# An encoder layer with two request groups: the small tile's mixing moves to the first phase, its feed-forward to the last

## The edit

The sample tile becomes tile 0. Its mixing runs alone in phase 0, prompt tile 0's mixing runs alone in phase 1, and feed-forward parts begin with phase 2, which holds that of prompt tile 0 beside the mixing of prompt tile 1. The sample tile's residual rows are stored to HBM after its mixing (spill) and read back in a late phase; its normed, transposed rows wait in a buffer of their own (ffnS). In phase 17 each weight block of prompt tile 15's feed-forward is also multiplied with the sample tile's 64 columns (sample_up) or its padded 128 columns of h (sample_down), in banks that the mixing part uses otherwise. The order of the weight conversions is changed to that in which the sample tile reads them, the first loads of feed-forward weights are placed at slot 46 of phase 1 or later in SyncE's order, and the staging of the caches and of the bias tables is moved.

```diff
--- before.py
+++ after.py
@@ -39,23 +39,22 @@
 def tiles_of(NSEQ, SEQ, NS, DSEQ):
 
     NT = SEQ // 512
-    tiles = []
+    tiles = [dict(kind="s", s=0, t=0, nb=1, nr=NS * DSEQ, ntok=NS * DSEQ, nseg=NS, L=DSEQ, last=True, row0=0,
+                  woff=512, vblk=[4])]
     for s in range(NSEQ):
         for t in range(NT):
             tiles.append(dict(kind="p", s=s, t=t, nb=4, nr=128, ntok=512, nseg=1, L=512, last=(t == NT - 1),
                               row0=s * SEQ + t * 512, woff=(t % 2) * 512, vblk=[(4 * t + b) % 8 for b in range(4)]))
-    tiles.append(dict(kind="s", s=0, t=0, nb=1, nr=NS * DSEQ, ntok=NS * DSEQ, nseg=NS, L=DSEQ, last=True, row0=0,
-                      woff=512, vblk=[4]))
     return tiles
 
 
-def casts_of(late_k):
+def casts_of():
 
 
     gu = [(g, i) for i in range(NF // 2) for g in "gu"]
-    order = [("in", i) for i in (0, 2, 1, 3, 4, 5, 6, 7)] + [("v", 0), ("v", 1)] + [("out", i) for i in range(4)]
-    ks, dn = [("k", 0), ("k", 1)], [("dn", half, i) for half in range(2) for i in range(6)]
-    return order + (gu + dn + ks if late_k else gu[:16] + ks + gu[16:] + dn)
+    dn = [("dn", half, i) for half in range(2) for i in range(6)]
+    return ([("in", i) for i in (4, 5, 6, 7)] + [(w, half) for w in "vk" for half in range(2)] +
+            [("in", i) for i in (0, 2, 1, 3)] + [("out", i) for i in range(4)] + gu + dn)
 
 
 def cast_slots(n):
...
@@ -241,15 +243,14 @@
         mpos[key] = now
         mn[mlast] += 1
 
-    xload_at = {}
     for p in range(J + 2):
         for s in range(NSLOTS):
             now += 1
-            if p >= 2 and s < tiles[p - 2]["nb"]:
+            if p >= 3 and s < tiles[p - 2]["nb"]:
                 xturn["n3", p - 2, s] = len(xturn)
-            if p < J and 5 <= s < 5 + tiles[p]["nb"]:
-                xload_at[p, s - 5] = now
-            if 1 <= p <= J:
+            if (p, s) == (J + 1, 4):
+                xturn["n3", 0, 0] = len(xturn)
+            if 2 <= p <= J:
                 j, ck = p - 1, chunk(p - 1, s)
                 if ck[0] in "gu":
                     take_f((ck[0], j, ck[1]), s % 4)
@@ -261,7 +262,7 @@
                             take_f(("d", j, ck[1], b), b)
                     if ck[2] % 2 == 0:
                         i = ck[2] // 2
-                        f_loads.append([(j, "dn", ck[1], i), 10 * j + 5 * ck[1] + i + 1 if i < 5 else
+                        f_loads.append([(j, "dn", ck[1], i), 10 * (j - 1) + 5 * ck[1] + i + 1 if i < 5 else
                                         ("d", j, ck[1], tiles[j]["nb"] - 1), now + (1 if i < 5 else 0)])
             for step in mix(p, s):
                 nbank = 3 if tiles[p]["kind"] == "p" else 2
@@ -287,23 +288,21 @@
                     for half in range(4):
                         m_loads.append([(p, "out", half), ("o", p, tiles[p]["nb"] - 1, 1)])
     xorder = list(xturn)
-    casts = casts_of(SEQ >= 1536)
+    casts = casts_of()
     cast_no = {key: i for i, key in enumerate(casts)}
     cast_at = cast_slots(len(casts))
-    castpos = lambda key: NSLOTS * cast_at[cast_no[key]][0] + cast_at[cast_no[key]][1] + 9
+    castpos = lambda key: max(NSLOTS * cast_at[cast_no[key]][0] + cast_at[cast_no[key]][1] + 9, NSLOTS + 46)
     fslot = {l[0]: i for i, l in enumerate(f_loads)}
     mslot = {l[0]: i for i, l in enumerate(m_loads)}
 
-    order = [(max(f_loads[i - NFW][2] if i >= NFW else 0, castpos(f_loads[i][0][1:]) if f_loads[i][0][0] == 0 else 0), 1,
+    order = [(max(f_loads[i - NFW][2] if i >= NFW else 0, castpos(f_loads[i][0][1:]) if f_loads[i][0][0] == 1 else 0), 1,
               i, ("f", i)) for i in range(len(f_loads))]
     order += [(mpos[m_loads[i - NMW][1]] if i >= NMW else 0, 0, i, ("m", i)) for i in range(len(m_loads))]
-    order += [(xload_at[1, b] - NSLOTS // 2, -1, b, ("x", b)) for b in range(tiles[1]["nb"])]
-    slot0 = xload_at[J - 1, 0] - 5
-    order += [(slot0 + 5, -2, 0, ("state",))]
+    order += [(17, -2, 0, ("state",))] + [(40 + 2 * b, -1, b, ("x", b)) for b in range(tiles[1]["nb"])]
     for sq in range(NS):
         for half in range(2):
-            order += [(slot0 + (28 + 7 * (sq - 1) + half if sq else 10), 2, half, ("ck", sq, half)),
-                      (slot0 + (31 + 7 * (sq - 1) + half if sq else 10), 3, half, ("cv", sq, half))]
+            order += [(28 + 7 * (sq - 1) + half if sq else 23, 2, half, ("ck", sq, half)),
+                      (31 + 7 * (sq - 1) + half if sq else 24, 3, half, ("cv", sq, half))]
     order = [o[3] for o in sorted(order, key=lambda o: o[:3])]
 
     with ExitStack() as es:
...
@@ -415,10 +417,19 @@
                 if r == 32:
                     sp.wait_ge(u_clr, 1)
                 sp.dma_start(out=rows[r:r + w.shape[0], :], in_=w).then_inc(u_rows, 16)
-            for b in range(4):
-                sp.dma_start(out=X[:, 0, b, :], in_=xp[b * 128:(b + 1) * 128, :]).then_inc(s_x0[b], 16)
+            sp.dma_start(out=X[0:NS * DSEQ, 0, 0, :], in_=xs).then_inc(s_x0[0], 16)
             sp.wait_ge(u_ext, 2)
             sp.dma_start(out=ext, in_=E8[:, 0:400]).then_inc(s_ext, 16)
+
+        def bias_tables(g):
+
+            g.wait_ge(s_ext, 16)
+            g.dma_start(out=biasT[:], in_=bass.AP(tensor=ext.tensor, offset=1, ap=[[1, 128], [400, 8], [1, 256]])
+                        ).then_inc(s_bias, 16)
+            g.wait_ge(u_clear, 1)
+            for s in range(4):
+                g.dma_start(out=biasN[16 * s:16 * s + 16, :, 48 - 16 * s:64 - 16 * s],
+                            in_=bass.AP(tensor=ext.tensor, offset=113, ap=[[1, 16], [400, 8], [1, 16]])).then_inc(s_bias, 16)
 
         def setup_gpsimd(g):
             for n in range(4):
@@ -432,7 +443,10 @@
                             base=-127, channel_multiplier=1).then_inc(u_id, 1)
             g.memset(cst[:, 40:41], -0.5).then_inc(u_half, 1)
             g.memset(cst[:, 41:42], 0.5).then_inc(u_half, 1)
+            g.memset(biasN[:], NEG).then_inc(u_clear, 1)
             for n in range(4, NCAST):
+                if n == 6:
+                    bias_tables(g)
                 cast(g, n)
...
@@ -523,11 +538,15 @@
                 return ya[0:T["nr"], b, :]
             return upre[0:T["nr"], b, 3:515] if T["kind"] == "p" else ya[0:T["nr"], 3, :]
 
-        xpar = (J - 1) % 2
-        cstK = lambda half: X[:, xpar, 1 + half, :].rearrange("p (c f) -> p c f", c=2)
-        cstV = lambda half: X[:, xpar, 3, :].rearrange("p (c f) -> p c f", c=2) if half == 0 else ya[:, 1:3, :]
-
-
+        staged = lambda i: hT[:, 4 * i:4 * i + 4, :].rearrange("p a c -> p (a c)").bitcast(F32).rearrange("p (c f) -> p c f", c=2)
+        cstK = lambda half: staged(half)
+        cstV = lambda half: staged(2 + half)
+
+        xS = ahead[0:NS * DSEQ, 0, :]
+        hS = tmp[:, 1, :, :].rearrange("p k c -> p (k c)").bitcast(BF16)[:, 0:NF * 128].rearrange("p (k c) -> p k c", c=128)
+        tS = lambda f: tmp[:, 0, 2 + f % 2, 0:NS * DSEQ]
+        SS3S, T3S, R3S = 76, 77, 78
+        psS = lambda which, f: (psM[f % 2], (psM[2], psO)[f % 2])[which == "u"]
 
         CV = lambda sg: 12 * (sg % 2)
         HV = lambda sg: 24 + 4 * (sg % 2)
...
                     i = pe.transpose(out=bf8(t)[:, k, 0:nr], in_=xsb[0:nr, q, k * 128:(k + 1) * 128],
                                      identity=ident[0:nr, 0:nr])
                 i.then_inc(m_filled[t], 1)
+
+            def sample_up(which, f, wv):
+
+                if which == "g" and f == 0:
+                    wait_taken(pe, ("t2", 0, 0))
+                    for t in range(3):
+                        pe.wait_ge(m_taken[t], mn[t])
+                    pe.wait_ge(d_fin, GRP[J])
+                if which == "g" and f >= 2:
+                    pe.wait_ge(d_sh, f - 1)
+                for k in range(8):
+                    i = pe.matmul(psS(which, f)[:, 0:NS * DSEQ], lhsT=wv[:, f % 2, k, :], rhs=ffnS[:, k, 0:NS * DSEQ],
+                                  start=(k == 0), stop=(k == 7))
+                i.then_inc(p_sg if which == "g" else p_su, 1)
+
+            def sample_down(half, c, wv):
+                if half == 0:
+                    pe.wait_ge(d_sh, 2 * c + 2)
+                if half == 0 and c == 0:
+                    pe.wait_ge(d_sg, NF)
+                for kf in (2 * c, 2 * c + 1):
+                    i = pe.matmul(psM[half][:], lhsT=hS[:, kf, :], rhs=wv[:, kf % 4, :], start=(kf == 0), stop=(kf == NF - 1))
+                if c == 10:
+                    i.then_inc(p_sd, 1)
 
             def feed_forward(j, s):
                 T = tiles[j]
@@ -606,6 +651,8 @@
                     if f % 2 == 0:
                         f_loaded(j, ck[0], f // 2)
                     wv = fw[:, fslot[j, ck[0], f // 2] % NFW, :].rearrange("p (k a c) -> p a k c", k=8, a=2)
+                    if j == J - 1:
+                        sample_up(ck[0], f, wv)
                     t = f_free((ck[0], j, f))
                     for k in range(8):
```

(136 more changed lines are left out.)

54 lines of the change are left out of this document (22 added, 32 removed).

## What the kernel has to compute

```python
def layer(x, conv_buf, h0, attend, norm_mix, w_in, conv_w, conv_b, ..., norm_ffn, w_gate, w_up, w_down):
    xn = rms_norm(x, norm_mix)
    proj = xn @ w_in                                  # 1024 x 2560
    u, g, q, k, v = jnp.split(proj, splits, axis=-1)  # 512 columns each
    uc, conv_new = causal_conv(u, conv_buf, conv_w, conv_b)
    h, h_last = rg_lru(uc, h0, lru_wa, lru_ba, lru_wx, lru_bx, lru_lambda)
    y_lru = jax.nn.gelu(g) * h
    y_att = attend(q, k, v)      # prompt: own chunk of 64 and 8 before; sample: 512 cached rows and its own 16
    mix = jnp.concatenate([rms_norm(y_lru, norm_lru_out), rms_norm(y_att, norm_attn_out)], axis=-1) @ w_out
    x = x + mix
    xn = rms_norm(x, norm_ffn)
    x = x + (jax.nn.silu(xn @ w_gate) * (xn @ w_up)) @ w_down   # 1024 x 2816, 1024 x 2816, 2816 x 1024
    return x, conv_new, h_last, k, v

# reference(): the same layer, once for x_prompt (32 x 2048 x 1024, no history) and once for
# x_sample (32 x 16 x 1024, with state_conv, state_lru, cache_k, cache_v), then rms_norm(., norm_final)
```

## The kernel as it stood

| what | value |
|---|---|
| time, median of 3 runs | 3340.33 us (3339.88 to 3792.74) |
| profiled execution, its own time | 3337.59 us |
| its span, slowest core | 3336.1 us (cores: 3321.1 to 3336.1) |
| TensorE busy | 3099.3 us, 93% |
| VectorE / ScalarE / GpSimd busy | 48% / 44% / 26% |
| mean granted TensorE clock | 0.972 to 0.975 |
| bytes moved by DMA | 569.44 MB, 171 GB/s |
| phase 0: last projection with the first eight weight blocks begins | 93.08 us |
| phase 0: SyncE issues the first load of a feed-forward block, then that of v | 130.07 us, 130.54 us |
| last matmul ends | 3319 us |
| TensorE busy from 224 to 424 us | 189.00 of 200 us, DMA share 0.99 |
| TensorE busy from 424 to 3089 us | 2631.45 of 2665 us, DMA share 0.53 |

### Its profile

One profiled execution on the slowest core, in us unless ns is written; L12 is line 12 of the kernel. 1 busy time (PEld: TensorE's weight loads), 2 busy tenths in 40 slices (PEclk: granted clock), 3 DMA queues, 4 the chain that ended last, 5 costly groups with the idle time before them and its releaser, 6 DMA issues.

```text
span 3336.1 us, 58668 instructions; the slowest of 8 cores (3321.1 to 3336.1 us)
## 1 busy us (share of the span) xinstructions
PE 3099.3 (93%) x18298; PEld 1532.7 (46%) x18298; DVE 1615.6 (48%) x2422; ACT 1464.2 (44%) x2671; POOL 853.0 (26%) x1467
## 2 busy tenths in 40 slices
PE   4269999999999999999999999999999999999984
PEld 1134545444444545444454545445454544445442
DVE  3236354544646455544646455553645455453432
ACT  3226345263625536263534526263534626363331
POOL 4233123141223213141222213131322313132121
PEclk8689999999999999999999999999999999999995
DMA  9999964555556364554546364555646365454946
GB/s 141 137 155 192 188 205 126 185 183 169 168 158 196 118 213 135 169 190 152 190 150 201 118 206 149 168 177 155 197 143 206 126 190 167 158 183 124 272 148 216
DMA packets 199192, 569.44 MB, mean 171 GB/s; under 512 B 23592, under 2 KB 62064, under 8 KB 198896
## 3 DMA queue, kind: packets, MB, share of 16 engines
q1 hardware_dynamic: 124928, 436.84, 43.8%
q0 software_dynamic: 72656, 128.03, 15.8%
q10 hardware_dynamic: 1312, 0.81, 0.1%
HBM read 549.29 MB, written 68.24 MB: 185 GB/s over the span
## 4 chain that ended last, share of the span: by engine, by line
PE 86%; DMA 4%; another core or an unknown queue 3%; issue 2%; DVE 1%; ACT 1%; POOL 1%; SPq 0%; DVEq 0%; ACTq 0%; POOLq 0%
PE psF L611 36%; PE psF L627 17%; PE psM L645 12%; PE psM L764 7%; PE psM L657 4%; PE psM L695 3%; DMA fw<-wsc 2%; PE psM L594 2%; PE psO L723 2%; PE psM L699 1%; DMA wsc<-w_in 1%; PE psM L666 1%; DVE X L1144 1%; DMA mw<-wsc 1%
## 5 line engine op out<-in xcount | busy, mean ns | idle before, releaser
L611 PE MATMUL psF<-ffnT,fw 128*128 128x512 bf16 (+1 forms) x5984 | 1318.5, 371 | 25.8 <-DMA fw<-wsc 20.0
L611 PEld LDWEIGHTS psF<-ffnT,fw 128*128 128x128 bf16 x5984 | 563.2, 99 | 651.0 <-issue 35.3
L627 PE MATMUL psF<-fw,hT 128*128 128x512 bf16 (+1 forms) x2860 | 662.1, 383 | 14.8 <-DMA fw<-wsc 13.8
L645 PE MATMUL psM<-actT,mw 128*128 128x512 bf16 (+1 forms) x2176 | 499.2, 374 | 23.6 <-DMA mw<-wsc 19.8
L627 PEld LDWEIGHTS psF<-fw,hT 128*128 128x128 bf16 (+1 forms) x2860 | 277.2, 99 | 327.9 <-issue 30.4
L807 ACT ACTIVATE scr<-psF 128x512 f32<-128x512 f32 (+1 forms) x374 | 214.0, 572 | 439.7 <-PE psF L611 437.9
L1013 DVE SCALAR_TENSOR_TENSOR hT<-scr,psF 128x512 bf16<-128x512 f32 (+1 forms) x374 | 246.9, 660 | 242.7 <-PE psF L611 208.5
L1009 DVE SCALAR_TENSOR_TENSOR scr<-scr,psF 128x512 f32<-128x512 f32 (+1 forms) x374 | 244.8, 654 | 213.1 <-ACT scr L807 212.9
L645 PEld LDWEIGHTS psM<-actT,mw 128*128 128x128 bf16 x2176 | 207.9, 99 | 278.5 <-issue 40.9
L926 ACT ACTIVATE pT<-psM 128x512 bf16<-128x512 f32 x464 | 252.5, 595 | 158.9 <-PE psM L699 129.7
L1208 POOL TENSOR_SCALAR st<-st 128x1 f32<-128x1 f32 (+1 forms) x195 | 52.0, 267 | 891.7 <-ACT xsb L815 336.9
(11 more groups left out here) (151 smaller groups left out, 3278.1 us busy)
## 6 DMA issues: line engine op xcount, KB each, us to landing
fw<-wsc SPq DMA_DIRECT2D x544, 512.0 KB, 5.2
mw<-wsc SPq DMA_DIRECT2D x248, 512.0 KB, 5.3
y_prompt<-X POOLq DMA_DIRECT2D x64, 512.0 KB, 7.1
tmp<-x_prompt POOLq DMA_DIRECT2D x56, 512.0 KB, 6.2
X<-x_prompt POOLq DMA_DIRECT2D x56, 512.0 KB, 5.4
fw<-wsc SPq DMA_DIRECT2D x34, 256.0 KB, 6.2
wsc<-w_in POOLq DMA_DIRECT2D x12, 512.0 KB, 62.0
wsc<-w_gate POOLq DMA_DIRECT2D x11, 512.0 KB, 53.8
```

Of the source, the lines that this page charges most:

```text
L611: i = pe.matmul(psF[t][:, TS], lhsT=wv[:, f % 2, k, :], rhs=ffnT[:, k, TS], start=(k == 0), stop=(k == 7))
L627: i = pe.matmul(psF[t][0:nr, :], lhsT=hT[:, kf, b * 128:b * 128 + nr], rhs=wv[:, kf % 4, :], start=(kf == 0), stop=(kf == NF - 1))
L645: i = pe.matmul(psM[t][:, TS], lhsT=wv[:, m % 2, k, :], rhs=actT[:, k, TS], start=(k == 0), stop=(k == 7))
```

## Measured

The edit cost 1.8% of the run time.

The new kernel takes 3404.28 us against 3340.11 us: a ratio of 1.0184, 95% interval 1.016 to 1.0207, some 61 us more. The forecast was 3328 us with a range up to 3375 us.

What follows compares the result with a forecast made beforehand. The prediction took TensorE to bound the middle phases, so the two ends decide: 3340 - 89 (end) + 93 (start) - 10 (waits) = 3334 us, stated as 3328 us because conversions may run ahead faster; range 3285 to 3375 us.

Steps and rivals of the forecast that it cites:

- the start: Before the first feed-forward: two mixing parts without feed-forward beside them take 317 us against 224, 93 us more.
- The gain at the end: Last stretch: prompt tile 15's feed-forward with the sample's, plus tail, takes 158 us against 247, 89 us less.
- Tile 0's mixing alone: At the start, without feed-forward beside it: old phase 0's 224 us less 25.7, 50 and some 27, about 122 us.
- The sample's mixing: New phase 0: last weights near 160 us; with the cached sequences and the output it takes 195 us.
- Waits that should go from the double phases: First feed-forward phase, 200 us before against 190 later, loses its waits for conversions: 10 us less.
- The rival named in the forecast: Single-buffered cache loads queue behind conversions, 20 us more for each of four sequences: about 3410 us; chance of slower 0.05.

## Afterwards

### Why the prediction was wrong

**The main cause.** The change pays at the end and loses more at the start. It puts two mixing parts one behind the other ahead of the first feed-forward, where there was one, and nothing runs beside either. The first feed-forward begins at 363.1 us instead of 224.1 on the slowest cores (360.7 instead of 215.9 in the median), 139 us later, and the end gives back 87.5 us. The forecast had 93 us for the start, and 46 us of the miss lie there; 26 more lie in the double phases. Even where the DMA engines are two thirds free, prompt tile 0's mixing alone takes 123 us for 82 us of TensorE time: this was measured with the 34 feed-forward conversions left out, once with the whole sample and once with a quarter of its attention. In the old kernel this same work ran during the conversion of its weights, in 216 us together. Now the sample stands in that place, with 49 us of TensorE work, and the 141 us of tile 0 come on top.

**The gain at the end (forecast 89 us, measured 87.5).** Right in both of its parts: 134 us for the joint feed-forward and 25 us of tail were measured where 134 and 24 were added up.

**Tile 0's mixing alone (forecast 122 us, measured 141).** The step subtracted the waits of the old phase 0 and took the rest as the new length. With the feed-forward conversions left out the stretch did take 123 us, but in the new kernel they had not ended: the DMA share in the stretch is 1.03, and GpSimd had 20 of the 50 conversions still to issue, in its fixed order ahead of small steps of the mixing. Seven issues put tile 0's first transposes off (TensorE idle 7.75 us there, 1.71 without these conversions), and one that waited for an earlier conversion to land was behind a wait of 19.02 us (8.95 without). These two places account for 16 of the 19 us by which the term was mis-sized. On the other cores the second wait was 8.5 to 18.6 us, so the slowest core shows the most of it.

**The sample's mixing (forecast 195 us, measured 222).** This is the step that failed most. The forecast put the last weights near 160 us and left 35 us behind them for the cached sequences and the output. The last projection weight came at 127 us, 33 us earlier than that, and what stood behind it took 95 us, 60 more; the early weights hid half of the error, which is luck. The 95 us are mostly the chain's own: with the feed-forward conversions left out TensorE waited for its last projection weight until 121 us, and the stretch ended at 210, still 88 us later; with the attention of one sequence only, and without these conversions, it ended at 188. In the new kernel a load of cached keys took 20.6 us to land in the median, 13.5 without the feed-forward conversions.

**Waits that should go from the double phases (forecast 10 us less, measured 16 more on the slowest core).** The forecast took this gain from the first double phase, 200 us against 190 later. Measured from feed-forward to feed-forward it took 199.6 us on the slowest core, against 203.7 in the old kernel, and 191 to 207 over the eight cores: most of its waits stayed. The other fourteen took 2661 to 2662 us on six cores, as in the old kernel, and 2682 us on the two slowest, whose clock was lower at times (last section). Over all fifteen, six of the eight cores took 2853 to 2868 us, against 2863 to 2878 us on the old kernel's eight.

**The rival named in the forecast** was that cache loads queue behind conversions at 20 us a sequence, 3410 us. The time is near that, the reason is not: with the loads of three sequences left out the first feed-forward came 14 us earlier in all, about 5 us a sequence where 20 were named.

**How the 145 us in the median are made up.** Leaving out the feed-forward conversions takes 32 us off the new start (and 12 off the old one). Leaving out three sequences of attention then takes 22 more, though only 10 while the conversions run. The remaining 307 us, against 216 in the old kernel, are the mixing weights' conversions (some 120 us in both kernels), a short sample part and the bare mixing of tile 0, 123 us. Chain and conversions stand side by side: with three sequences left out tile 0's first matmul came at 210.7 instead of 227.8 us, but from there to the first feed-forward it took 140.3 instead of 130.3 us. The cover is small, 12 us at the start where two profiles of an untouched start differ by 6, and in the whole time the two cuts add up (55 and 27 us alone, 82 together).

**How the conversions hold the start** is known in part. Taking GpSimd's semaphore waits away changed nothing at the first feed-forward (361.8 us, and 348.6 against 350.8 us with one sequence); with one sequence GpSimd stood idle 22.90 us at the issue itself instead, and TensorE 24.16 us behind it. So mixing steps queued behind an issue in GpSimd's order wait in either form while the DMA engines are full. A run in which the conversions stand behind these steps in GpSimd's order would have shown what their place alone costs; it was not made.

The Trainium skill, page "DMA: Bandwidth & Descriptors", section "Queues, rings and completion order", says that a DMA engine takes turns between the queues that have work, a packet at a time. The traces agree as far as they go: a weight load from SyncE's queue landed in 13.5 us in the median while GpSimd's conversions kept the engines full, and in 7.4 us in the run without the feed-forward conversions, over the first 340 us of each; in the first 120 us of that run, with the mixing weights' conversions in flight, it was 13.0 us. The conversions themselves took 47.5 to 99.6 us in the median to land.

### What to carry to other kernels

A hole in the utilisation at the start is not free room if what makes it is a full DMA queue: the piece moved in brings its own loads, and the piece that used the hole before has to go somewhere. Before moving work, ask what ran in the hole, and what that costs with nothing beside it; here a mixing phase of 82 us of TensorE time needs 123 us with nothing beside it, while a mixing and a feed-forward together take 192 us (2882 us for 15 such phases) and the last feed-forward, with the sample's but no mixing beside it, 134 us. Riding small work along with weights that are loaded anyway (the last stretches shrank from 247 us to 159) is sound; the loss came only from where the sample's other half had to go, so judge the two halves of such a change apart. And give a chain of small dependent steps its own time, read from a place where it ran, not what is left of the stretch: here 35 us were left for what took 95.

### What the runs showed of the hardware

**A granted clock of 0.82 on two of eight cores.** Windows of the new kernel, first core 0, then core 7:

```profile
425.00:430.00 5.00, 5.00 (x24) 2.25 (x23) 3.54 (x5) 4.90 (x7) 0.79 (x2) 1.00 0.43 107
577.00:582.00 5.00, 5.00 (x31) 2.50 (x29) 4.71 (x6) 0.60 (x1) 0.00 (x0) 1.00 0.47 138
```

```profile
425.00:430.00 5.00, 5.00 (x21) 2.11 (x20) 0.96 (x2) 1.71 (x3) 2.18 (x3) 0.82 0.66 227
577.00:582.00 5.00, 5.00 (x22) 2.11 (x21) 1.85 (x3) 0.60 (x1) 0.00 (x0) 0.85 1.04 279
```

Cores 6 and 7 began their first feed-forward at 363.2 and 363.1 us. In the double phases the trace has 26 such stretches of 4 to 6 us on each of them, at the same moments on both, one each on cores 4 and 5, and no such train on cores 0 to 3, in the old kernel's profile, or in those of six of the other runs. At 5 us x 0.18 each that is 23 us; these two cores needed 2881 and 2882 us where the other six needed 2853 to 2868. They set the time of the profiled execution, 17.6 us behind the next core. In the other two executions of the new kernel cores 4 and 5 were the last, the slowest of all 12 and 15 us behind the other six, without a profile that would say why. So some 15 of the 61 us are probably this and not the change's structure; the medians of the eight cores lie 55 us apart. Why the two fell into it is open: that they ran in step is seen, that it is the cause is not shown.

The Trainium skill, page "TensorE: Matmul & The Clock Gate", section "Seeing it yourself", tells of a peak-current limiter that takes a whole die to 13/16 of the clock, 81%, while three or more of its cores run dense matmuls. The value agrees with these rows; that the whole die is taken and held there does not, as cores 4 and 5 kept 1.00 but for one stretch each, and as eight busy cores mostly ran at 1.00. Here the measurement decides.

**The sample's lone mixing mostly ran at the lower clock, and no cost of it shows.** From 120 to 210 us in the run without feed-forward conversions the granted clock was 0.52 on core 7, near the 1.2 GHz level, with TensorE busy for 35 of 90 us. On cores 1 and 5 of the same execution it was 0.99, near the 2.4 GHz level, with TensorE busy for 35 of 90 us as well. These two began their first feed-forward at 328.4 and 329.0 us, the other six, at 0.52 to 0.54, at 328.2 to 333.3 us. The chain there waits mostly for other engines.

**An issue can stall with no wait in it.** With every semaphore wait ahead of the conversions taken out and 37 of the 50 issued, GpSimd stood idle 16.4 to 29.2 us in front of the next one, on all eight cores (22.90 us on core 0), with the DMA engines full. This was not expected. What the issue waited for is not shown.
